# Two tiles of a layer project in turn and share one pass over the merge's and output's weights, with DMA transposes in all units

## The chip, the cores and the metric

The program runs on all 8 cores of one Trainium2 chip. Each core works on its own requests (two prompt sequences of 2048 tokens and four running streams of 64) and holds its own copy of the weights. The time is device microseconds of the slowest core; the profile is one execution, seen on that core.

## The reference

A hybrid encoder of two layers, each one mixer with two branches:

```python
h = rms_norm(x, norm_g) * (1 + scale) + shift            # scale, shift, gate from silu(c) @ w_ada + b_ada
u, v, z_a, q, f, i, z_b, g_a, g_b = split(h @ w_in)      # nine projections of width 1024
y_a = gelu(u) * (tril(W_s) layer_norm(gelu(v)) + b_s) * silu(z_a)          # chunks of 128 positions
# per head (8 heads, state 128x128): S_t = diag(f_t) S_{t-1} + k_t i_t^T,  o_t = S_t^T silu(q_t)
y_b = rms_norm_head(o) * silu(z_b)
m = sigmoid(g_a) * (y_a @ w_pa) + sigmoid(g_b) * (y_b @ w_pb)
x = x + gate * (m @ w_o)
# after both layers: y = rms_norm(x, final_g)
```

Outputs are y of prompts and streams, the new states, and the normalised v of the streams.

## The kernel before

**Units.** A core has nine tiles: eight of 512 prompt tokens (0 to 7) and the streams' 256 (8). A unit is one tile in one layer, (t, l). Their order (`UNITS`) is (0,0) (1,0) (0,1) (1,1) (2,0) (3,0) (2,1) (3,1) ... (6,0) (7,0) (6,1) (8,0) (7,1) (8,1): 18 units, 0 to 17.

**A unit.** The weights of a layer are 24 blocks of 1 MB in bf16. Blocks 0 to 13 are the projections: f and i interleaved (0 to 3), q (4, 5), z_b (6, 7), v (8, 9), u (10, 11), z_a (12, 13). Blocks 14 to 21 (`B_MRG`) are the merge, each with 128 columns of w_pa, w_pb, g_a and g_b; 22 and 23 (`B_O`) are w_o. A group of eight matmuls of 128x512 fills one of eight PSUM banks; banks are given out in turn, and a bank waits until its reader is done. The recurrence's score, state and output products stand between the groups of z_b, v and u (the function's `dense_order`, step i). Six further blocks per layer hold w_ada for scale, shift and gate; eight of them (`ADA`) are worked between the blocks of units 0 to 2, two, four and two.

**Weights.** Four buffers `wb` take the blocks in turn; block w+4 may be loaded when TensorE is done with block w. In its first uses a block comes from fp32 in HBM (`wall`) by a DMA that POOL issues and that casts (`casts`); at the use `kept_at` says SP stores the bf16 form in `wsc` (`keep`), and from then on SP loads that (`load`). There are 440 blocks, 136 of them casts. SP and POOL issue their DMAs in program order, between their other waits.

**Transposes.** The decayed keys kd of each head have to be transposed to tokens (kdT), and y_b from tokens to features (ybT). In units 0 to 7 TensorE does this (`kt`, `yT`) and DVE copies the result; from unit 8 (`by_dma`) SP issues DMA transposes, eight for kd (at load 8 and 10) and eight for y_b (at load 16). `kd` has room for four heads: POOL makes head 4 (`decayed`) when the first four transposes have landed.

**Norm.** The sum of squares of a unit's x is made by POOL in the merge of the unit before (`norm_sums`: eight squares, seven sums), with a cast between; TensorE adds over partitions (`stat`), ScalarE makes the root, DVE multiplies (`normed`) and ScalarE writes h (`h_chunk`). After layer 1, ScalarE squares x (`squares`), POOL adds (`quick_sums`), and DVE scales the tile in the projections of the next unit (`final`), from where SP stores it and loads the next x.

**DVE and POOL in the dense steps.** For a block of four heads POOL makes the root of the head norm and multiplies silu(z_b) (L1156, L1157, L1161), DVE multiplies o (`head_gate`, L925), then masks scores (`masked`) and updates the state; the next output product waits for those masks. Four more steps behind, LayerNorm, the spatial products and y_a follow.

## Time and profile before

| | |
|---|---|
| Median of 2 runs | 3333.6 us (3329.27 to 3337.93) |
| The profiled execution | 3335.82 us; its span on the slowest core 3334.3 |
| Spans of the eight cores | 3315.5 to 3334.3 us |
| Busy: TensorE, DVE, ScalarE, POOL | 95%, 62%, 49%, 44% of the span |
| HBM read, written | 648.82 MB, 78.64 MB |
| Chain that ended last | PE 67%, DMA 11%, ACT 6%, POOL 5%, DVE 5%, issue 5% |

The page cuts the span in 40 slices; TensorE's digits are 8 and 9 but for the first slice, the granted clock is at 9 (0.9 or more of 2.4 GHz) nearly throughout, and DMA engines are busy at 8 or 9 tenths in the first ten slices and 5 or 6 from the twentieth on. In the rows below a time is counted from the span's start. The units start at 46.8, 256.7, 467.0, 661.8, 868.8, 1058.3, 1240.7, 1428.1, 1616.4, 1796.9, 1975.1, 2153.3, 2337.7, 2518.2, 2696.5, 2874.3, 3007.1 and 3198.6 us.

### The profile page before, as it was taken

Reading aid. Unit: us, or ns where it says so; the run is one execution under the profiler, and the core shown is the slowest. Engines: PE = TensorE matmul, PEld = TensorE weight load, DVE = VectorE, ACT = ScalarE, POOL = GpSimd, SP = SyncE. Lnnn points to the kernel's source line nnn. Section 1 sums busy time; section 2 is a strip of 40 time slices with the busy share of each in tenths; the row PEclk is TensorE's granted clock in tenths of the full one; section 3 lists DMA queues with packets and bytes.
Section 4 is the critical chain, followed back from the end, with each engine's and each line's share of the span. In section 5 each row is a group of like instructions: output and inputs, shape, how many; then the busy total and the mean of one; then the engine's idle time right before and its main releaser. Section 6 shows DMA issues by size and latency. Waiting matters only on the chain.

```text
span 3334.3 us, 57099 instructions; the slowest of 8 cores (3315.5 to 3334.3 us)
## 1 busy us (share of the span) xinstructions
PE 3163.5 (95%) x18462; PEld 1579.7 (47%) x18462; DVE 2069.6 (62%) x3887; ACT 1630.8 (49%) x3978; POOL 1475.8 (44%) x1685
## 2 busy tenths in 40 slices
PE   4898899898999999999999999999999999989987
PEld 2444445344454544445454545444444445464446
DVE  4746557384675748485675757484747566556556
ACT  4524355272553537273544546373635364536363
POOL 3434616354452535445462525353643534353434
PEclk9999999999999999999999999999999999978999
DMA  8999968988788577777565545465555445795467
GB/s 158 193 191 177 193 142 144 199 168 202 170 206 204 169 191 176 174 200 204 181 196 164 148 157 164 150 198 165 171 177 171 152 162 167 218 269 164 146 221 247
DMA packets 170158, 604.29 MB, mean 181 GB/s; under 512 B 92176, under 2 KB 98704, under 8 KB 104720
## 3 DMA queue, kind: packets, MB, share of 16 engines
q1 hardware_dynamic: 148272, 445.44, 41.0%
q0 software_dynamic: 21600, 155.20, 27.7%
q8 instruction: 159, 2.61, 0.3%
q14 instruction: 127, 1.04, 0.1%
HBM read 648.82 MB, written 78.64 MB: 218 GB/s over the span
## 4 chain that ended last, share of the span: by engine, by line
PE 67%; DMA 11%; ACT 6%; POOL 5%; DVE 5%; issue 5%; POOLq 0%; DVEq 0%; SPq 0%; ACTq 0%
PE pb L406 46%; PE pb L413 15%; DMA sb_wb<-wall 8%; DMA sb_wb<-wsc 2%; POOL sb_xa L1038 2%; PE pb L500 1%; ACT sb_h L642 1%; DMA wsc<-sb_wb 1%; PE pb L511 1%; POOL sb_fr L1165 1%; PE pb L513 1%; POOL sb_fr L1115 1%; PE pb L475 1%; POOL sb_kd L1096 1%; DVE sb_x L831 1%
## 5 line engine op out<-in xcount | busy, mean ns | idle before, releaser
L406 PE MATMUL pb<-sb_h,sb_wb 128*128 128x512 bf16 (+1 forms) x6912 | 1521.7, 373 | 71.2 <-DMA sb_wb<-wall 41.3
L406 PEld LDWEIGHTS pb<-sb_h,sb_wb 128*128 128x128 bf16 x6912 | 674.4, 99 | 794.7 <-issue 133.0
L413 PE MATMUL pb<-sb_wb,sb_h 128*128 128x512 bf16 x3264 | 770.3, 387 | 28.5 <-DMA sb_wb<-wall 18.4
L998 DVE SCALAR_TENSOR_TENSOR sb_fr<-sb_fr,pb 128x512 f32<-128x512 f32 (+1 forms) x288 | 189.5, 658 | 660.0 <-PE pb L406 660.0
L770 ACT ACTIVATE sb_fr<-pb 128x512 f32<-128x512 f32 (+1 forms) x288 | 164.2, 573 | 726.6 <-PE pb L406 629.3
L413 PEld LDWEIGHTS pb<-sb_wb,sb_h 128*128 128x128 bf16 x3264 | 317.1, 99 | 396.4 <-issue 72.9
L1115 POOL TENSOR_TENSOR sb_fr<-sb_fr 128x512 f32<-128x512 f32 (+1 forms) x144 | 174.1, 1209 | 545.7 <-DVE sb_fr L863 545.7
L406 PE MATMUL pb<-sb_gu,sb_wb 128*128 128x512 bf16 (+1 forms) x1152 | 261.0, 370 | 3.6 <-DVE sb_gu L986 3.6
L406 PE MATMUL pb<-sb_kdT,sb_wb 128*128 128x512 bf16 (+1 forms) x1152 | 260.4, 369 | 0.0
L406 PE MATMUL pb<-sb_vtok,sb_wb 128*128 128x512 bf16 (+1 forms) x1152 | 242.3, 369 | 1.8 <-DVE sb_vtok L1000 0.3
L1165 POOL TENSOR_TENSOR sb_fr<-sb_fr,sb_gu 128x512 f32<-128x512 f32 (+1 forms) x144 | 161.0, 1119 | 179.0 <-ACT sb_fr L752 178.9
L1029 POOL DMA_DIRECT2D sb_wb<-wall x136 | 79.1, 583 | 356.2 <-PE pb L406 312.8
L1038 POOL TENSOR_TENSOR sb_xa<-sb_xa,sb_fr 128x512 f32<-128x512 f32 (+1 forms) x70 | 85.0, 1214 | 294.0 <-ACT sb_fr L654 285.1
L860 DVE TENSOR_TENSOR_SCAN sb_fr<-sb_rmask,sb_fr 128x512 f32<-128x512 bf16 (+1 forms) x144 | 189.3, 1315 | 33.4 <-ACT sb_fr L694 33.3
L762 ACT ACTIVATE sb_gu<-pb 128x128 f32<-128x128 f32 x544 | 142.8, 277 | 85.5 <-PE pb L513 79.2
L752 ACT ACTIVATE sb_fr<-pb 128x512 f32<-128x512 f32 (+1 forms) x144 | 82.5, 573 | 199.6 <-PE pb L406 166.4
L406 PEld LDWEIGHTS pb<-sb_gu,sb_wb 128*128 128x128 bf16 x1152 | 113.8, 99 | 127.9 <-issue 4.7
L642 ACT ACTIVATE sb_h<-sb_xn,sb_mod 128x512 bf16<-128x512 f32 (+1 forms) x192 | 118.8, 680 | 113.3 <-DVE sb_xn L824 113.2
L406 PEld LDWEIGHTS pb<-sb_vtok,sb_wb 128*128 128x128 bf16 x1152 | 112.9, 98 | 128.3 <-issue 10.2
L406 PEld LDWEIGHTS pb<-sb_kdT,sb_wb 128*128 128x128 bf16 x1152 | 113.6, 99 | 123.2
L1156 POOL TENSOR_SCALAR sb_ss<-sb_ss 128x4 f32<-128x4 f32 x136 | 28.5, 210 | 318.1 <-ACT sb_gu L762 317.7
L730 ACT ACTIVATE sb_Zb<-sb_S,sb_fac 128x128 bf16<-128x128 f32 x512 | 162.3, 390 | 2.1 <-DVE sb_S L920 1.6
(155 smaller groups left out, 4698.8 us busy)
## 6 DMA issues: line engine op xcount, KB each, us to landing
sb_wb<-wsc SPq DMA_DIRECT2D x304, 1024.0 KB, 6.0
sb_wb<-wall POOLq DMA_DIRECT2D x136, 1024.0 KB, 12.8
wsc<-sb_wb SPq DMA_DIRECT2D x48, 1024.0 KB, 8.8
yp<-sb_x SPq DMA_DIRECT2D x8, 2048.0 KB, 10.4
sb_x<-xp SPq DMA_DIRECT2D x7, 2048.0 KB, 14.0
sb_Bsp<-bspd SPq DMA_DIRECT2D x17, 512.0 KB, 8.1
sb_x<-xp POOLq DMA_DIRECT2D x1, 2048.0 KB, 12.7
sb_x<-spw POOLq DMA_DIRECT2D x1, 2048.0 KB, 19.6
```

Source lines behind the costliest of these rows:

```text
L406: ins = e.matmul(p_[:, :T], lhsT=w_[:, kc, j * 128:(j + 1) * 128], rhs=src[:, kc, :T], start=kc == 0, stop=kc == 7)
L413: ins = e.matmul(p_[:, :], lhsT=h_[:, kc, tb * 128:(tb + 1) * 128], rhs=w_[:, kc, :], start=kc == 0, stop=kc == 7)
L642: e.activation(out=hT[u % 2][:, c, c0:c1], in_=xn[:, c % 2, c0:c1], func=AF.Identity, scale=mod[:, l, 8 + c, sq_:sq_ + 1], bias=mod[:, l, ...
L730: e.activation(out=Zb[:, b % 2, h, :], in_=S[:, l, h, :], func=AF.Identity, scale=fac[:, h, b, 0:1]).then_inc(t_Zb.sem, 1)
L752: e.activation(out=E(k % 2)[:, :T], in_=pbank[where[("za", u, k)]][:, :T], func=AF.Silu)._wait_ge(full, nfull[("za", u, k)]).then_inc(t_z. ...
L762: e.activation(out=junk[n % 2][:, j * 128:(j + 1) * 128], in_=pbank[where[("o", u, n)]][:, j * 128:(j + 1) * 128], func=AF.Square, accum_o ...
L770: e.activation(out=gate[k % 4][:, :T], in_=pbank[where[("g", u, k)]][:, :T], func=AF.Tanh, scale=0.5)._wait_ge(full, nfull[("g", u, k)]).t ...
L860: e.tensor_tensor_scan(out=C(r)[:, :T], data0=rmask[:, 0:512] if q["p"] else rmask[:, 512:768], data1=E(r)[:, :T] if l else L(r)[:, :T], i ...
L998: e.scalar_tensor_tensor(out=gate[k % 4][:, :T], in0=gate[k % 4][:, :T], scalar=1.0, in1=pbank[where[("pm", u, k)]][:, :T], op0=ALU.add, o ...
L1038: e.tensor_tensor(out=xa[:, 0, :T], in0=xa[:, 0, :T], in1=C(c % 2)[:, :T], op=ALU.add)._wait_ge(t_xs.sem, t_xs.at(rnd, c + 1)).then_inc(t_ ...
L1115: e.tensor_tensor(out=W(r)[:, :T], in0=C(r)[:, :T], in1=W(r)[:, :T], op=ALU.subtract)._wait_ge(t_rel.sem, t_rel.at(u, s + 1)).then_inc(t_a ...
L1165: e.tensor_tensor(out=E(k % 2)[:, :T], in0=E(k % 2)[:, :T], in1=gu[:, k, :T], op=ALU.mult)._wait_ge(t_z.sem, t_z.at(u, k + 1)).then_inc(t_ ...
```

## The change

Units 0 to 11 form six groups of two (`GROUPS`), the tiles of one layer. A group runs the projections of its first unit, then those of its second, then one merge for both: each merge block is loaded once and used for the gates of both and then for both products, and both blocks of w_o are held while they serve both. Units 12 to 17 run as before. gu and kdT exist twice, and the merged rows of the second unit take itok's place. All eight modulation blocks stand in the first group's merge. All transposes of all units are DMA transposes issued by SP; the identity matrix and TensorE's transposes are gone. `kept_at` has new values: blocks 0 to 13 are cast in their first two to five uses, merge blocks in their first two (layer 0) or first (layer 1). Both programs have 136 casts of blocks; loads from `wsc` are 304 before and 244 now, stores to it 48 in both.

The norm of a group's second unit ("beside") moves into the projections of the first: POOL makes squares and sums on the even steps 0 to 14 and also the multiplication on steps 20 to 27, ScalarE h on 21 to 28. For the first unit of a layer-1 group ("fast") ScalarE squares x as the output products update it. For the first unit of a layer-0 group ("early") x is read from HBM into szb and ktl during the merge ahead, and its partner's into gu and kdT of the second side; x is read again later for the sum. After a layer-1 group two tiles wait for the final norm; both are scaled in the projections of the next unit, the first from step s = 5 on.

```diff
+GROUPS = [[u, u + 1] for u in range(0, 12, 2)] + [[u] for u in range(12, NU)]
...
+def weight_order():
+    out = []
+    for g, us in enumerate(GROUPS):
+        l = UNITS[us[0]][1]
+        for u in us:
+            out += [(l, b, u, None) for b in range(B_MRG)]
+        for b in range(B_MRG, B_ADA):
+            out.append((l, b, None, g))
...
-    if b % 2 and b >= 5:
-        return 0 if b >= 15 else 1
-    return 2 if b in (0, 2, 6, 10, 14, 18, 22) else 3
+    if b >= B_MRG:
+        return 1 - l
+    return 1 + (b + 1) % 4
...
-    nc = bass.Bass("TRN2", target_bir_lowering=False)
+    nc = bass.Bass("TRN2", target_bir_lowering=False, dynamic_dma_scratch_size=4096)
...
-                    if h >= 4 and not by_dma(u):
-                        kt(h - 4)
+                    if h == 4 and NORM[u] == "early":
+                        stat(("final", UNITS[u - 1][0]), 512)
...
+            def merge_both(g):
+                a, b = GROUPS[g]
+                for dc in range(8):
+                    w, w_ = weights()
+                    for u in (a, b):
+                        for j in range(2):
+                            gate_group(u, w_, 2 * dc + j)
+                    for u in (a, b):
+                        for j in range(2):
+                            merge_group(u, w_, 2 * dc + j)
+                    done(w)
+                    ada_block(g, dc)
...
+                    if beside and i % 2 == 0 and i < 16:
+                        norm_sums(u + 1, i // 2)
+                    if beside and 20 <= i < 28:
+                        normed(u + 1, i - 20)
...
+            def k_tokens(u, hf):
+                for h in range(4 * hf, 4 * hf + 4):
+                    e.wait_ge(t_kd.sem, t_kd.at(u, (h + 1) * (1 if shape_of(UNITS[u][0])["p"] else 2)))
+                    e.dma_start(out=kdTs[u % 2][:, :, h * 128:(h + 1) * 128], in_=kd[:, h % 4, :], transpose=True).then_inc(d_kt[hf].sem, 16)
...
+                    if i == 2 and second:
+                        y_features(u - 1)
...
+                    if i == 9 and NORM[u] == "early":
+                        store_y(UNITS[u - 2][0])
+                    if i == 12 and NORM[u] == "early":
+                        load_x(t)
+                    if i == 13 and NORM[u] == "early":
+                        store_y(UNITS[u - 1][0])
```

What stands on the engines, at three places. TensorE, the last steps of unit 0's projections and what follows (gu and vtok, kdT name y_a, v and y_b; L555 and L597 are the spatial product). Before:

```order
L406 MATMUL pb<-sb_h,sb_wb 128x512 x8
L555 MATMUL pb<-sb_WTs,sb_vtok 128x128 x4
L374 MATMUL pb<-sb_scb,sb_wb 128x6 x32
L406 MATMUL pb<-sb_h,sb_wb 128x512 x32
L406 MATMUL pb<-sb_gu,sb_wb 128x512 x8
L406 MATMUL pb<-sb_kdT,sb_wb 128x512 x8
```

and of the change:

```order
L471 MATMUL pb<-sb_h,sb_wb 128x512 x8
L597 MATMUL pb<-sb_WTs,sb_vtok 128x128 x4
L471 MATMUL pb<-sb_h,sb_wb 128x512 x16
L486 MATMUL pb<-sb_wb,sb_h 128x512 x8
L471 MATMUL pb<-sb_h,sb_wb 128x512 x8
```

Where the gates and products of the merge followed the last spatial product, f and i of unit 1 follow it now.

POOL, the dense steps of unit 0, from the head norm (L1156 to L1161, now L1358 to L1363) on. Before:

```order
L1156 TENSOR_SCALAR sb_ss<-sb_ss 128x4
L1157 TENSOR_TENSOR sb_rg<-sb_ss,sb_mhalf 128x4
L1161 TENSOR_TENSOR sb_xn<-sb_szb,sb_rg 128x512
L1029 DMA sb_wb<-wall 128x4096
L1156 TENSOR_SCALAR sb_ss<-sb_ss 128x4
```

and of the change:

```order
L1225 DMA sb_wb<-wall 128x4096
L1260 TENSOR_TENSOR sb_xa<-sb_x 128x512
L1262 TENSOR_TENSOR sb_xa<-sb_xa 128x512
L1260 TENSOR_TENSOR sb_xa<-sb_x 128x512
L1262 TENSOR_TENSOR sb_xa<-sb_xa 128x512
L1358 TENSOR_SCALAR sb_ss<-sb_ss 128x4
L1359 TENSOR_TENSOR sb_rg<-sb_ss,sb_mhalf 128x4
L1363 TENSOR_TENSOR sb_xn<-sb_szb,sb_rg 128x512
L1225 DMA sb_wb<-wall 128x4096
L1260 TENSOR_TENSOR sb_xa<-sb_x 128x512
L1262 TENSOR_TENSOR sb_xa<-sb_xa 128x512
```

A square and a sum of the next unit's norm now stand ahead of the head norm and between its blocks.

SP, from unit 0's offsets on. Before:

```order
L1230 DMA bspd<-sb_Bsp 128x1024
L1230 DMA bspd<-sb_h 128x1024 x2
L1230 DMA bspd<-sb_xa 128x1024
L1232 DMA sb_x<-xp 128x4096
L1198 DMA wsc<-sb_wb 128x4096 x5
```

and of the change:

```order
L1483 DMA sb_kdT<-spw 128x2048
L1455 DMA_TRANSPOSE sb_kdT<-sb_kd 128x4x128 x8
L1518 DMA bspd<-sb_Bsp 128x1024
L1518 DMA bspd<-sb_h 128x1024 x2
L1518 DMA bspd<-sb_gu 128x1024
L1464 DMA_TRANSPOSE sb_kdT<-sb_szb 128x4x128 x8
L1432 DMA wsc<-sb_wb 128x4096
L1455 DMA_TRANSPOSE sb_kdT<-sb_kd 128x4x128 x4
```

SP now issues sixteen transposes in each unit, between its stores and loads, where it had none before unit 8.

## Rows read from the trace of the kernel before

**Rows 1.** The page: the span, and the busy time of the engines.

```profile
span 3334.3 us, 57099 instructions; the slowest of 8 cores (3315.5 to 3334.3 us)
...
PE 3163.5 (95%) x18462; PEld 1579.7 (47%) x18462; DVE 2069.6 (62%) x3887; ACT 1630.8 (49%) x3978; POOL 1475.8 (44%) x1685
```

**Rows 2.** Busy time by stretch: all engines, TensorE clock, DMA share, GB/s.

```profile
core 6: us, PE busy (x) PEld busy (x) DVE busy (x) ACT busy (x) POOL busy (x), PEclk, DMA share, GB/s
46.80:2448.10 2401.30, 2321.07 (x13389) 1126.47 (x13390) 1535.73 (x2791) 1181.46 (x2860) 1099.99 (x1242) 0.99 0.72 178
46.80:178.90 132.10, 122.42 (x808) 61.85 (x809) 100.54 (x211) 67.24 (x185) 67.42 (x84) 0.97 0.94 175
178.90:256.70 77.80, 72.44 (x330) 31.78 (x327) 31.30 (x43) 18.15 (x27) 25.41 (x27) 0.98 1.01 195
256.70:395.90 139.20, 121.58 (x865) 63.16 (x864) 90.89 (x178) 67.31 (x185) 67.93 (x85) 0.94 0.99 185
...
661.80:788.50 126.70, 117.14 (x739) 59.18 (x739) 97.63 (x185) 79.83 (x202) 69.90 (x88) 0.96 0.93 193
788.50:868.80 80.30, 72.14 (x323) 32.09 (x324) 27.91 (x39) 21.18 (x32) 23.77 (x23) 0.96 0.65 158
868.80:987.10 118.30, 114.49 (x740) 58.28 (x738) 93.86 (x179) 69.47 (x190) 66.48 (x81) 0.99 0.84 210
...
1058.30:1170.50 112.20, 112.05 (x737) 57.41 (x736) 88.25 (x170) 66.22 (x184) 59.66 (x72) 1.00 0.62 175
...
1796.90:1904.90 108.00, 108.00 (x673) 54.03 (x672) 78.71 (x155) 66.44 (x184) 56.71 (x67) 1.00 0.54 152
1904.90:1975.10 70.20, 70.11 (x326) 31.72 (x324) 32.04 (x50) 18.63 (x28) 20.03 (x16) 1.00 0.47 164
```

**Rows 3.** Waits of TensorE: us in total, times, longest.

```profile
PE pb L406 <- DMA sb_wb<-wall: 41.3, 20, 5.8
PE pb L406 <- DMA sb_wb<-wsc: 21.5, 7, 8.1
...
PE pb L413 <- DMA sb_wb<-wall: 18.4, 6, 4.4
```

**Rows 4.** Groups of TensorE: its own transposes (count, busy us, mean ns, idle).

```profile
L449 PE MATMUL pb<-sb_identb,sb_kd 128*128 128x128 bf16 x256 | 25.0, 220 | 3.7 <-POOL sb_kd L1096 2.7 <-DVE sb_kdT L887 0.6
L524 PE MATMUL pb<-sb_identb,sb_szb 128*128 128x128 bf16 x256 | 17.4, 223 | 0.0
```

**Rows 5.** The page, DMA queues: packets, MB, share of sixteen engines.

```profile
DMA packets 170158, 604.29 MB, mean 181 GB/s; under 512 B 92176, under 2 KB 98704, under 8 KB 104720
...
q1 hardware_dynamic: 148272, 445.44, 41.0%
q0 software_dynamic: 21600, 155.20, 27.7%
```

**Rows 6.** DMA issues: count, KB each where known, us to landing.

```profile
sb_kdT<-sb_kd SPq DMA_TRANSPOSE x80, 2.5
...
sb_identb<-identb SPq DMA_DIRECT2D x1, 32.0 KB, 24.2
```

**Rows 7.** Timelines of POOL and DVE in unit 9, and two POOL lines (ns min/median/max).

```profile
1854.97 1.04 POOL L1161 TENSOR_TENSOR sb_xn<-sb_szb,sb_rg 128x512 f32<-128x512 bf16 x1
...
1856.12 0.69 DVE L925 TENSOR_TENSOR sb_szb<-pb,sb_xn 128x512 bf16<-128x512 f32 x1 [2.11 <-POOL sb_xn L1161]
...
L1061 POOL TENSOR_TENSOR sb_xa<-sb_x x128: 607/1039/1537, 181.0 to 3144.3; 128x512 f32<-128x512 f32 x120, 128x256 f32<-128x256 f32 x8
...
L1063 POOL TENSOR_TENSOR sb_xa<-sb_xa x119: 721/1266/1797, 183.6 to 3145.0; 128x512 f32<-128x512 f32 x105, 128x256 f32<-128x256 f32 x14
```

**Rows 8.** Timelines of TensorE and SP in unit 9.

```profile
1852.12 3.62 PE L413 MATMUL pb<-sb_wb,sb_h 128*128 128x512 bf16 x16
...
1861.42 3.62 PE L413 MATMUL pb<-sb_wb,sb_h 128*128 128x512 bf16 x16
...
1844.11 5.12 SPq L1248 DMA_TRANSPOSE sb_kdT<-sb_kd  x4
```

More of the change, by code:

```diff
@@ L49 @@
 NU = len(UNITS)
+GROUPS = [[u, u + 1] for u in range(0, 12, 2)] + [[u] for u in range(12, NU)]
+GROUP_OF = {u: g for g, us in enumerate(GROUPS) for u in us}
+SIDE = {u: k for us in GROUPS for k, u in enumerate(us)}
+NORM = {0: "first"}
+for _u in range(1, NU):
+    if _u >= 14:
+        NORM[_u] = "plain"
+    elif SIDE[_u] or _u == 13:
+        NORM[_u] = "beside"
+    else:
+        NORM[_u] = "fast" if UNITS[_u][1] else "early"
+QUICK = [("norm", 0)]
+for _g, _us in enumerate(GROUPS):
+    if UNITS[_us[0]][1] == 1:
+        QUICK += [("final", UNITS[_u][0]) for _u in _us]
+    elif len(_us) == 2:
+        QUICK.append(("norm", _us[0] + 2))
+RSTDS = [("norm", 0)]
+for _u in range(1, NU):
+    RSTDS.append(("norm", _u))
+    if NORM[_u] == "early":
+        RSTDS += [("final", UNITS[_u - 2][0]), ("final", UNITS[_u - 1][0])]
+    elif _u > 12 and UNITS[_u - 1][1] == 1:
+        RSTDS.append(("final", UNITS[_u - 1][0]))
+RSTDS.append(("final", NPT))
+QUICK_ADDS = {tag: 6 if tag[0] == "norm" and tag[1] else 7 for tag in QUICK}
 def shape_of(t):
@@ L1012, in dve_prog @@
+            for g, us in enumerate(GROUPS):
+                for u in us:
+                    projections(u)
+                if len(us) == 2:
+                    merge_both(g)
+                else:
+                    merge_alone(g)
             final(8, 0, 8)
@@ L1015, in pool_prog @@
             nxt = [0]
-            def casts(u, i):
-                w = pos[(u, i)] if i >= 0 else first_w[u] - 1
-                if w + 1 < len(order) and order[w + 1][1] >= B_ADA:
-                    w += 1
-                for w in range(nxt[0], min(w + NW, len(order) - 1) + 1):
-                    l, b = order[w]
-                    if is_cast(unit_w[w], b):
-                        if w >= NW:
-                            e.wait_ge(full, used[w - NW])
-                            if w - NW in kept:
-                                e.wait_ge(*kept[w - NW])
-                        e.dma_start(out=wb[w % NW][:, :, :].rearrange("p a b -> p (a b)"), in_=wall[l, b]).then_inc(d_p[w % NW], 16)
-                    nxt[0] = w + 1
@@ L1067, in pool_prog, with projections @@
                 e.dma_start(out=ada_land[b], in_=wall[0, B_ADA + b]).then_inc(d_ada[b], 16)
-            casts(0, -1)
-            quick_sums(("norm", 0), 512)
-            for u, (t, l) in enumerate(UNITS):
+            casts(-1)
+            quick_sums(("norm", 0), 512, in_frames)
+            def projections(u):
+                t, l = UNITS[u]
                 q = shape_of(t)
@@ L1249, in sp_prog @@
-                    if i == 16 and by_dma(u):
-                        NS = 2 * q["NB"]
-                        e.wait_ge(full, nfull[("U", u, NS - 1, 0 if q["p"] else 1)])
-                        for k in range(NS):
-                            b, hf = k // 2, k % 2
-                            e.wait_ge(t_yb.sem, t_yb.at(u, k + 1))
-                            e.dma_start(out=ybT[:, 4 * hf:4 * hf + 4, b * 128:(b + 1) * 128], in_=szb[:, b, hf * 512:(hf + 1) * 512], transpose=True).then_inc(d_yT, 16)
@@ L1277, in sp_prog @@
                         e.dma_start(out=sp_out[l, q["seq"]], in_=S[:, l]).then_inc(d_sp[l], 16)
-                    load(2 if i in ADA.get(u, {}) else 1)
+                    load(2 if (g, i - 14) in ADA else 1)
+            for g, us in enumerate(GROUPS):
+                for u in us:
+                    projections(u)
+                merge(g)
             for k in range(2):
```

790 lines of the change are left out of this document (485 added, 305 removed).

## The prediction

> **What bounds the kernel now.** I read five views in this order. The page's first part: TensorE is busy 95% of the span, no other engine above 62% [rows 1], so a change pays only through TensorE's own work, the waits before it, or its clock. Second, busy time by stretch, with the stretches cut where a unit's projections (14 weight blocks) and its merge and output (10 blocks) begin [rows 2]. The undisturbed stretches are those of unit 9: 108.0 us of projections, 70.2 us of merge. From the first unit's start to the end of unit 12's projections there are 13 projections and 12 merges: 13 x 108.0 + 12 x 70.2 = 2246.4 us would do; the row says 2401.3. So 154.9 us are to be had in the part that the change touches; what lies behind (unit 12's merge and five units) stays as it is, 3334.3 - 2448.1 = 886.2 us, and so do the 46.8 us ahead.
>
> Where do the 154.9 us lie? Three merges, the first of them unit 0's (7.6 us too long) and the last unit 3's (10.1), are 25.5 too long, the other nine together about 2: 27.7 in all. The rest, 127.2, is in projections: units 0, 1, 3 and 4 have 24.1, 31.2, 18.7 and 10.3. Unit 5 is 4.2 us over with no idle time: that is TensorE's own transposes, which units 0 to 7 have; the two groups are 42.4 us busy [rows 4], partly overlapped, so 8 x 4.2 = 33.6 us of the path. About 9 us of the rest is work that stays (the spatial offsets' products and the modulation's products in units 0 to 2).
>
> Third, who TensorE waited for: weights cast from fp32, 41.3 + 18.4 us, and weights already in bf16, 21.5 us [rows 3]. Each wait also lowers the clock: unit 1's projections have a mean of 0.94, that is about 8 us on top of 17.6 idle [rows 2]. The DMA share says why: 0.94, 0.99 and 0.93 in the projections of units 0, 1 and 3 and 1.01 in unit 0's merge; it is 0.54 in unit 9.
>
> **The change part by part.**
> *Fewer weights.* One pass over the ten blocks serves two tiles in six groups, so 60 of 440 loads go. But the order of the two programs shows 136 casts in each (SP's loads from the bf16 copy fall from 304 to 244): what goes is the cheap kind, and mostly where the queues have room. Prices [rows 5]: the casting queue spent 27.7% of 3334.3 = 924 us on 155.2 MB, 5.95 us per MB, so 6.2 us of all sixteen engines for a cast block of 1.05 MB; the other queue 41.0% on 445.4 MB, 3.07 us per MB, 3.2 us for a bf16 block. Moreover the casts move: 98 of 128 now fall in projections, where it was 84.
>
> *Merges.* A block now feeds 13.7 us of TensorE instead of 6.8. The fullest merge has 18 casts, 112 us in 148 us of work. POOL's norm sums, which stood between the casts of a merge, are gone from the first of them. I let the 25.5 us of the three merges go, keep the 2 of the others, and put back 8 us for the eight modulation products, now all in the first merge, and 6 for the six group ends, where the next norm waits for squares: merges 27.7 to 16. **Gain 12.**
>
> *TensorE's transposes go.* **Gain 33.6.** In their place DVE does the eight multiplications as in unit 9, whose stretch shows that this costs TensorE nothing.
>
> *Projections against DMA.* Demand per unit, against 108 us: unit 0: 14 casts 87, offsets' source, x and the four stores of the offsets 19, eight k transposes. What a transpose costs the engines no row shows; 16 of them in unit 9 lie within a share of 0.54, and it is between 0 and the 1.28 us at which SP issues them one after another (four in 5.12 us, [rows 8]); I take 0.8. Unit 0 then needs 113. Unit 1: 87 + three kept blocks 10 + both kinds of transposes 13 = 110. Unit 2: 95. Unit 3: 110. Unit 4: 11 casts 68, 3 loads and 4 stores 22, two y tiles stored 13, x read twice 13, transposes 6: 122. Units 5, 6 and 8 each 95 to 98. Units 0, 1 and 3 now had 0.93 to 0.99 and lost 20, 27 and 15 us beyond the transposes. As unit 1 loses its four modulation blocks (25 us of casts) I let units 0 to 3 be 20, 16, 4 and 10 us over 108, unit 4 its 14 us overrun plus clock and the waits below, 22, and units 5 to 12 together 30. Bounds: 0 for all waits if prefetch covers them, and twice unit 1's 27 for the worst pair.
>
> *The next norm beside the projections.* POOL gets 15 operations on the even steps and 8 more behind. The place is tight. For a block of heads POOL works until 1856.01; DVE waited 2.11 us for it, multiplies until 1856.81 and makes the masks behind it, about 1 us, for products at 1861.42 [rows 7, 8]: some 3.5 us of slack. TensorE's two steps take 4.65 us [rows 8]; a square and a sum are 1.04 + 1.27 and the gaps, 2.5 us of POOL, so a pair of steps becomes 4.9. POOL falls 2 to 3 us behind and DVE with it: I take 1.5 us per first unit (seven), and about 6 in units 4, 8 and 12, where DVE also has two final norms. This is in the 22 and the 30 above.
>
> The page "SBUF — State Buffer" of the Trainium skill (section on the shared port) says that a DVE operation with two SBUF inputs and a GpSimd operation that reads SBUF lock each other out. Here the square took 1.04 us as a rule and 1.54 at most [rows 7], so 0.5 us at each collision; by the rule, all 15 colliding, a first unit would lose up to 7 us more, and seven of them 50; that would be 3345, and I give it 0.03, inside the first case's upper end.
>
> *Sum.* Projections 127.2 to 20 + 16 + 4 + 10 + 22 + 30 = 102: gain 25, the transposes' 33.6 included (the rest becomes 9 worse, for transposes, moved casts and double reads of x in full projections). With the merges' 12: 37. The profiled span 3334.3 minus 37 = 3297; the runs' median is 3333.6, so I say **3295 us**, 1.2% less.
>
> **The rivals.**
> *Slower: transposes starve behind casts.* TensorE's identity matrix is a load of 128 rows of 256 bytes, 32 KB. Beside the casts at the start it landed after 24.2 us, where a transpose in the late units took 2.5 [rows 6]. So a small transfer moves one record for each 8 KB record of a cast, eight per engine in 6.2 us. A transpose has some 500 to 600 records (92,176 under 512 bytes, 152 transposes): over 30 per engine, 25 us beside unbroken casts instead of 2.5. In units 0 to 3 casts are nearly unbroken. Then POOL stands before kd's fifth head until four transposes have landed, issues no cast meanwhile, and TensorE waits for the second four: about 12 us (two casts in flight), and about as much before y_a for the eight of y. 25 us per unit full of casts; units 4 to 8 count with their share of casts (11 + 7 + 11 + 7 + 3 of 14), 6.8 units in all: 170 us, less some 45 us of weight waits that fall into the same time. 3295 + 125 = 3420. It decides from about 13 us per unit (then no gain is left). Against it: nothing before shows transposes beside casts, and a crossbar transfer may move several rows in a turn; then 3 to 5 us each, little over the 2.5 of the late units, which hold nothing up. If an engine took several of a transpose's records for each record of a cast, it would pass in about two turns of 6.2 us, half the price: 3295 + 60 = 3355.
>
> The page "DMA: Bandwidth & Descriptors" of the Trainium skill (section "Queues, rings and completion order") says that an engine drains a whole packet, typically 9 to 17 descriptors, before it turns to the next queue. The start of the trace cannot tell it from one record each, since both give a step of 6.2 us; by that rule of the Trainium skill the half price would be the right one.
>
> *Faster: nothing waits for weights.* If the prefetch of four blocks and a merge with slack ahead of each pair suffice, projections keep 9 us of work and about 25 for POOL, DVE and the two busiest units: 127 to 34, a gain of 93, with the merges 105: 3230. For it: unit 4 at a share of 0.84 idled only 4 us [rows 2]. Against: the casts crowd into projections, and slack from a merge is worth four blocks at most.
>
> *The change does nothing that can be measured.* The bf16 loads saved lie where nothing waits and the new ones where all waits: 3334. It is the upper part of the first case.
>
> **How the numbers follow.** Likeliest case 0.45, its own range 3255 to 3345; starving 0.35, of which 0.10 at half price, 3345 to 3450 with its middle at 3400; no waits 0.20, 3215 to 3265. Within 2% (3267 to 3400; about what a measurement of this kernel can tell) lie nearly all of the first and half of the second, with 0.50. Faster 0.30: the third and the first's lower end. Slower 0.20. Range 3235 to 3410 leaves out a tenth on each side.
>
> **What would show it.** Projections of unit 9 at 108 us and of unit 5 without its 4.2 us: transposes. Merges of pairs at 140 to 150 us and no wait for weights in them. In units 0 to 4 DMA shares above 0.9 and waits for sb_wb<-wall in projections only: my case; TensorE waiting for sb_kdT or DVE for sb_kdT<-sb_szb, with landings above 10 us: the rival; shares under 0.85: the faster one. TensorE waiting for DVE's sb_ATs or sb_szb in even units: the POOL term. I am wrong if pairs of late units (8 to 11) are longer than 2 x 108 + 140 by more than 15 us.

## The result, and the profile after

The changed kernel takes 3704.1 us (median of 11 runs, 3688.6 to 4002.1; before 3339.2 in 10 runs beside it): 10.9% slower, ratio 1.1088 (1.1046 to 1.113). The forecast was 3295 us, with a range of 3235 to 3410. In some executions one half of the chip has a lower clock: the ratios, and the times of before given beside a run, leave these out, and the four kernels of one set, in which cores 0 to 3 were low throughout, are compared by the slowest of cores 4 to 7.

First the page of the changed kernel, the lines that answer to [rows 1, 5].

```profile
span 3700.2 us, 55851 instructions; the slowest of 8 cores (3636.9 to 3700.2 us)
...
PE 3173.1 (86%) x17956; PEld 1561.3 (42%) x17956; DVE 2004.4 (54%) x3767; ACT 1665.9 (45%) x4022; POOL 1529.0 (41%) x1713
...
DMA packets 231865, 566.96 MB, mean 153 GB/s; under 512 B 160800, under 2 KB 167328, under 8 KB 172448
...
q1 hardware_dynamic: 210128, 410.29, 40.3%
q0 software_dynamic: 21456, 153.10, 25.3%
```

TensorE is busy as long as before, 3173 us for 3163 (without its 512 transposes, at a mean granted clock of 0.94 for 0.98), and the span is 366 us longer. The casts are as many as before (153 MB for 155) and the other queue moved less (410 MB for 445), but in 61,856 more packets, 160,800 of the 231,865 under 512 bytes, as there are 280 transposes for 152. Now the busy time by stretch, as in [rows 2]: first the whole of units 0 to 12 without unit 12's merge; then the projections of units 0 and 1 and their common merge, those of units 2 and 3 and their merge, those of unit 5, and what follows unit 12's projections.

```profile
core 1: us, PE busy (x) PEld busy (x) DVE busy (x) ACT busy (x) POOL busy (x), PEclk, DMA share, GB/s
47.10:2817.20 2770.10, 2348.97 (x12884) 1114.68 (x12885) 1472.39 (x2671) 1223.14 (x2911) 1166.73 (x1282) 0.93 0.68 142
47.10:205.30 158.20, 125.32 (x682) 59.36 (x683) 96.06 (x189) 75.14 (x195) 92.41 (x102) 0.89 0.78 151
205.30:356.20 150.90, 115.39 (x676) 56.37 (x673) 83.64 (x166) 69.39 (x188) 69.40 (x85) 0.88 0.83 129
356.20:527.00 170.80, 148.96 (x905) 70.28 (x902) 56.26 (x95) 33.02 (x52) 18.45 (x25) 0.93 0.79 124
527.00:692.90 165.90, 116.95 (x676) 57.01 (x675) 82.39 (x156) 84.88 (x207) 89.67 (x103) 0.86 0.73 97
692.90:865.60 172.70, 116.23 (x676) 56.00 (x674) 85.47 (x170) 78.97 (x200) 67.54 (x85) 0.84 0.97 118
865.60:1021.30 155.70, 141.53 (x647) 63.49 (x645) 59.73 (x85) 36.46 (x58) 38.79 (x37) 0.96 0.71 172
1182.30:1323.20 140.90, 115.20 (x675) 55.39 (x673) 85.09 (x167) 70.28 (x189) 68.36 (x81) 0.90 0.83 147
2817.20:3700.20 883.00, 818.21 (x4946) 442.39 (x4943) 523.18 (x1073) 426.16 (x1087) 348.25 (x412) 0.96 0.58 189
```

The part that the change touches grew from 2401.3 to 2770.1 us, by 368.8; what lies behind it is 883.0 us for 886.2. Added up over all 13, the projections are 1851.5 us for 1531.2 (320.3 more), and the merges of the six pairs 918.6 for 870.1 (48.5 more). In unit 2's projections, which are 165.9 us for 116.8, the DMA engines are less busy than before (0.73 for 0.81); in unit 3's, 172.7 for 126.7, they are at 0.97, but move 118 GB/s for the 193 of [rows 2]. In both less is moved in more time, so the sum of bytes is not what the units wait for. TensorE's waits (total, times, longest):

```profile
PE pb L552 <- DMA sb_kdT<-sb_kd: 157.6, 13, 26.7
PE pb L486 <- DMA sb_wb<-wall: 92.5, 13, 20.8
PE pb L471 <- DVE sb_fr L1137: 65.2, 6, 27.6
```

and those of POOL and DVE on transposes:

```profile
POOL sb_kd L1301 <- DMA sb_kdT<-sb_kd: 184.6, 9, 39.8
...
DVE sb_kdT L1128 <- DMA sb_kdT<-sb_szb: 93.2, 10, 34.2
```

Against [rows 3] the wait for kdT is new (157.6 us), and so is that for DVE's L1137, which frees a bank only after DVE has waited for the transposes of y_b. Waits for cast blocks at L486 grew from 18.4 to 92.5 us (with those at L471, from 59.7 to 114.6), as casts are issued by POOL, and POOL stood 184.6 us before kd's fifth head. The transposes of kd (L1455), issue to landing, in units 0 to 7 and then from unit 9 on (both min/median/max):

```profile
DMA to landing us min/median/max: 2.4/13.6/50.1
```

```profile
DMA to landing us min/median/max: 2.4/2.4/9.0
```

In [rows 6] the median was 2.5 us. Unit 2 shows the cost in one place. From the first of its eight transposes to the last SP needs 69.67 us, where it took 5.12 for four in unit 9 [rows 8]:

```profile
556.19 69.67 SPq L1455 DMA_TRANSPOSE sb_kdT<-sb_kd  x8
```

The fourth alone took 12.3 us to issue and landed 50.1 us after its issue. Most of the rest is no issuing: SP stands before the fifth, whose head POOL has not made, as POOL itself stands 39.83 us until the fourth has landed:

```profile
616.90 1.04 POOL L1301 TENSOR_TENSOR sb_kd<-sb_ktl,sb_fac 128x512 bf16<-128x512 bf16 x1 [39.83 <-DMA sb_kdT<-sb_kd]
```

### The profile page after: what moved, and what is told of

Read it like the earlier page. It is cut to its first block, busy times and chain, and to the rows that moved or that the text cites. A ratio compares the mean times of both kernels' runs of the same rounds, so it can differ in the third digit from the quotient of the medians.

```text
span 3700.2 us, 55851 instructions; the slowest of 8 cores (3636.9 to 3700.2 us)
## 1 busy us (share of the span) xinstructions
PE 3173.1 (86%) x17956; PEld 1561.3 (42%) x17956; DVE 2004.4 (54%) x3767; ACT 1665.9 (45%) x4022; POOL 1529.0 (41%) x1713
## 2 busy tenths in 40 slices
DMA packets 231865, 566.96 MB, mean 153 GB/s; under 512 B 160800, under 2 KB 167328, under 8 KB 172448
## 3 DMA queue, kind: packets, MB, share of 16 engines
q14 instruction: 127, 1.04, 0.1%
## 4 chain that ended last, share of the span: by engine, by line
PE 50%; POOL 12%; DMA 10%; issue 7%; ACT 7%; SPq 6%; DVE 6%; another core or an unknown queue 1%; POOLq 0%; DVEq 0%; ACTq 0%
PE pb L471 38%; PE pb L486 9%; DMA sb_kdT<-sb_kd 6%; SPq L1455 3%; DMA sb_wb<-wall 3%; SPq L1464 3%; POOL sb_fr L1367 2%; DVE sb_fr L1025 1%; POOL sb_kd L1301 1%; POOL sb_xa L1260 1%; POOL sb_xa L1268 1%; POOL sb_xa L1262 1%; POOL sb_xn L1363 1%; ACT sb_fr L795 1%
## 5 line engine op out<-in xcount | busy, mean ns | idle before, releaser
L471 PE MATMUL pb<-sb_h,sb_wb 128*128 128x512 bf16 (+1 forms) x6912 | 1513.9, 372 | 127.7 <-DVE sb_fr L1137 65.2
L471 PEld LDWEIGHTS pb<-sb_h,sb_wb 128*128 128x128 bf16 x6912 | 672.9, 99 | 858.8 <-issue 182.8
L486 PE MATMUL pb<-sb_wb,sb_h 128*128 128x512 bf16 x3264 | 788.4, 395 | 112.2 <-DMA sb_wb<-wall 92.5
L486 PEld LDWEIGHTS pb<-sb_wb,sb_h 128*128 128x128 bf16 x3264 | 323.6, 101 | 513.0 <-issue 185.0
L471 PE MATMUL pb<-sb_gu,sb_wb 128*128 128x512 bf16 (+1 forms) x1152 | 261.8, 371 | 7.2 <-DVE sb_gu L1140 7.2
L471 PE MATMUL pb<-sb_kdT,sb_wb 128*128 128x512 bf16 (+1 forms) x1152 | 260.1, 369 | 0.0
L1367 POOL TENSOR_TENSOR sb_fr<-sb_fr,sb_gu 128x512 f32<-128x512 f32 (+1 forms) x144 | 173.7, 1209 | 205.4 <-ACT sb_fr L863 205.2
L1301 POOL TENSOR_TENSOR sb_kd<-sb_ktl,sb_fac 128x512 bf16<-128x512 bf16 x128 | 159.3, 1254 | 184.6 <-DMA sb_kdT<-sb_kd 184.6
L552 PE MATMUL pb<-sb_itok,sb_kdT 128*128 128x128 bf16 x576 | 59.3, 232 | 187.4 <-DMA sb_kdT<-sb_kd 157.6
L1086 DVE SCALAR_TENSOR_TENSOR sb_S<-sb_S,sb_fac,pb 128x128 f32<-128x128 f32 x528 | 148.1, 342 | 127.3 <-PE pb L552 123.9
L1234 POOL TENSOR_TENSOR sb_xa<-sb_xa,sb_kd 128x512 f32<-128x512 f32 x60 | 76.2, 1270 | 333.6 <-ACT sb_kd L750 329.1
L1025 DVE TENSOR_TENSOR_SCAN sb_fr<-sb_rmask,sb_fr 128x512 f32<-128x512 bf16 (+1 forms) x144 | 190.2, 1321 | 35.3 <-ACT sb_fr L798 35.2
L1091 DVE TENSOR_TENSOR sb_szb<-pb,sb_xn 128x512 bf16<-128x512 f32 x136 | 92.5, 680 | 189.1 <-POOL sb_xn L1363 189.1
L1140 DVE TENSOR_TENSOR sb_gu<-sb_fr 128x512 bf16<-128x512 f32 (+1 forms) x144 | 136.3, 946 | 75.5 <-POOL sb_fr L1367 73.5
L471 PEld LDWEIGHTS pb<-sb_gu,sb_wb 128*128 128x128 bf16 x1152 | 113.5, 99 | 132.8 <-issue 12.1
```

What stands on the lines that cost most here:

```text
L471: ins = e.matmul(p_[:, :T], lhsT=w_[:, kc, j * 128:(j + 1) * 128], rhs=src[:, kc, :T], start=kc == 0, stop=kc == 7)
L486: ins = e.matmul(p_[:, :], lhsT=h_[:, kc, tb * 128:(tb + 1) * 128], rhs=w_[:, kc, :], start=kc == 0, stop=kc == 7)
L1025: e.tensor_tensor_scan(out=C(r)[:, :T], data0=rmask[:, 0:512] if q["p"] else rmask[:, 512:768], data1=E(r)[:, :T] if l else L(r)[:, :T], i ...
L1086: e.scalar_tensor_tensor(out=S_, in0=S_, scalar=f_, in1=pbank[where[("U", u, k, sub)]][:, i * 128:(i + 1) * 128], op0=ALU.mult, op1=ALU.ad ...
L1140: e.tensor_tensor(out=gus[u % 2][:, fc, :T], in0=C(fc % 2)[:, :T], in1=E(fc % 2)[:, :T], op=ALU.mult)._wait_ge(t_s.sem, t_s.at(u, fc + 1)) ...
L1301: e.tensor_tensor(out=halves(kd[:, h % 4, :]), in0=halves(ktl[:, h, :]), in1=fac[:, h, :, 4:6].unsqueeze(3).to_broadcast([128, 4, 2, 64]), ...
```

## Experiments

**Undo one half of the change: TensorE transposes in units 0 to 7, pairs kept.** The identity matrix, `kt`, `yT` and their copies on DVE are back; POOL makes heads 4 to 7 at the place of before.

```diff
+def kd_dma(u):
+    return u >= 8
+def y_dma(u):
+    return u >= 8
...
+                    if h >= 4 and not kd_dma(u):
+                        kt(h - 4)
...
+                    if n in (NS + 2, NS + 3) and i % 2 == 0 and not y_dma(u):
+                        for h in range(4):
+                            yT(4 * (n - NS - 2) + h)
```

> The changed kernel with TensorE's transposes and the identity matrix back in units 0 to 7, all else kept (pairs, casts, norm beside the projections). Theory A: the 369 us over before go but the 4.2 us per unit for the transposes stay, and my other terms hold: 3295 + 34 = about 3330 us (3290 to 3370), no wait of TensorE for weights above what before had. Theory B: 3600 us or more.

Measured: 3401.1 us, ratio 1.0228 (1.0205 to 1.0251), 71 more than my 3330. Before is at 3323.6 beside it, where the ratio of the changed kernel, 1.1088, would make 3685. So 284 of some 361 us come from the DMA transposes and 77 from the pairs (by the medians of all runs, 3704 and 3328, it is 303 and 73). Its merges of the first and second pair and its projections of units 8, 10 and 12:

```profile
301.70:448.00 146.30, 146.30 (x904) 69.80 (x902) 51.83 (x84) 33.30 (x52) 18.31 (x25) 1.00 0.80 133
693.10:834.20 141.10, 140.09 (x648) 63.36 (x646) 54.10 (x74) 36.77 (x58) 38.55 (x37) 1.00 0.77 180
1624.30:1759.40 135.10, 116.73 (x677) 56.79 (x676) 95.97 (x166) 79.94 (x203) 94.18 (x94) 0.94 0.76 217
2010.30:2138.30 128.00, 113.95 (x675) 55.76 (x674) 82.02 (x156) 84.14 (x206) 83.13 (x91) 0.95 0.57 164
2393.70:2520.60 126.90, 113.79 (x678) 56.00 (x677) 93.72 (x165) 78.61 (x201) 89.42 (x89) 0.97 0.63 203
```

The merges are what was hoped for: 146.3 and 141.1 us with 1 us of waiting at most (148.9 and 158.3 before), 849.3 for all six pairs, 20.8 less than before. The projections are 93.5 us longer, and most of it lies where neither weights nor transposes were short before: units 8, 10 and 12 take 135.1, 128.0 and 126.9 for 110.3, 108.1 and 110.3.

**Do that half alone: the kernel before with DMA transposes in all units.**

```diff
-    return u >= 8
+    return u >= 0
...
-        d_kt = [tick(f"d_kd_tok{i}", 0, 4, first=8, step=16) for i in range(2)]; d_yT = sem("d_y_feat")
+        d_kt = [tick(f"d_kd_tok{i}", 4, 4, step=16) for i in range(2)]; d_yT = sem("d_y_feat")
```

> The kernel before, its order of units and weights untouched, with DMA transposes in units 0 to 7 too (280 transposes for 152). Theory A (each 256 B record of a transpose gets one turn beside an 8 KB record of a cast, so transposes land 20 to 38 us late where casts run, and POOL, DVE and TensorE wait): the same stalls appear without any pairs: 3334 - 34 + some 200 to 300 = 3500 to 3600 us, TensorE waiting for sb_kdT<-sb_kd by over 100 us. Theory B (pairs, double x reads and the norm beside the projections make the waits, transposes are only late because the engines that feed them are): 3300 to 3350 us, no landing over 10 us.

Measured: 3546.9 us (one run), 223 more than the 3323.6 beside it. Waits of TensorE and POOL:

```profile
PE pb L500 <- DMA sb_kdT<-sb_kd: 128.4, 12, 23.2
POOL sb_kd L1096 <- DMA sb_kdT<-sb_kd: 119.4, 6, 37.5
```

The same waits without any pair (DVE's for y_b is 134.5 us), and the projections of units 0 to 3 are 666.2 us for 514.8. Theory A stands as to the cause and the place of the waits; its count of records is tried next. The loss fades as the casts do: unit 4 is 125.4 us (118.3 before), unit 8 and later as before.

**Is it the number of records? Plain copies in place of the transposes,** in pieces of 256 bytes and in rows of 1 KB. Both leave the transposition out.

```diff
-                    e.dma_start(out=kdTs[u % 2][:, :, h * 128:(h + 1) * 128], in_=kd[:, h % 4, :], transpose=True).then_inc(d_kt[hf].sem, 16)
+                    e.dma_start(out=kdTs[u % 2][:, :, h * 128:(h + 1) * 128], in_=kd[:, h % 4, :].rearrange("p (b t) -> p b t", b=4)).then_inc(d_kt[hf].sem, 16)
...
-                    e.dma_start(out=kdTs[u % 2][:, :, h * 128:(h + 1) * 128], in_=kd[:, h % 4, :], transpose=True).then_inc(d_kt[hf].sem, 16)
+                    e.dma_start(out=kdTs[u % 2][:, h % 4, h // 4 * 512:(h // 4 + 1) * 512], in_=kd[:, h % 4, :]).then_inc(d_kt[hf].sem, 16)
```

(the first for 256 bytes, the second for 1 KB; y_b alike)

> The changed kernel with each DMA transpose replaced by a plain DMA copy at the same place, of the same tile into the same tile in pieces of 256 bytes (512 of them); the transposition is left out. Theory A in its form 'one record, one turn': landings stay over 20 us beside casts and the time stays at 3600 to 3700 us. Rival A2, the crossbar form of the transfer itself is what starves or holds the queue: copies land in 5 us and the time is 3280 to 3340 us.

> As the copies of 256 bytes, but in rows of 1 KB (128 per tile, 8 per DMA engine); the transposition is left out. Theory A: 8 turns beside 8 KB records are about 5 us, landings 5 to 8 us, time 3280 to 3340 us. If not the number of records but SP's place in the program or the bytes matter: 3600 us or more.

Measured: 3508.8 us with 256 bytes (mean of two runs), 3474.6 with 1 KB (one). Neither form of the theory holds as I put it. Issue to landing of kd's copies in units 0 to 3, of 256 bytes and then of 1 KB:

```profile
DMA to landing us min/median/max: 2.3/9.5/41.1
```

```profile
DMA to landing us min/median/max: 2.0/9.1/35.2
```

The transposes of these units have 16.1 us in the median and 50.1 at most. A quarter of the records brings the longest from 41.1 to 35.2 us and the time down by 34. Without any transposes or copies in units 0 to 7 the pair kernel would be at 3375 to 3388 (TensorE's transposes off, 1.6 to 3.3 us a unit by the kernels with casts once, below). So of some 300 us up to 3685, about 90 to 100 are paid by any transfer at that place of SP's queue beside casts, even one of eight records per engine; 34 by the number of records; and 176 by the transposing form. That form also takes the engines' time. The non-cast queue in the stretch up to unit 8, with transposes (1870.9 us) and then with 256-byte copies of the same bytes (1689.1 us):

```profile
q1 hardware_dynamic: 83744, 120.08, 31.3%
```

```profile
q1 hardware_dynamic: 81696, 120.08, 21.8%
```

That is 586 us for 368: 1.7 us of all sixteen engines more for each of 128 transposes. From unit 8 on, with hardly a cast, it is 904 us for 863 (50.7% of 1782.2 and 48.6% of 1775.1), 0.3 us for each of 152. It also holds SP: on the page's chain of work SP's issuing has 6% of the span (some 220 us) with transposes and 2% (70) with 256-byte copies. How the 176 us divide between the two was not tried.

How a copy stands behind casts can be read too. In unit 2 of the 256-byte kernel POOL issued a cast at 558.58 us and SP, with nothing of its own under way, a copy at 558.71; issue to landing of the cast and then of the copy:

```profile
DMA to landing us min/median/max: 8.9/8.9/8.9
```

```profile
DMA to landing us min/median/max: 9.2/9.2/9.2
```

The copy lands 0.4 us behind the cast, and so did eight of the ten copies of units 0 to 7 that SP issued in such a place (within 1 us, after 8.2 in the median). The copy has 32 records per engine, and at one for each record of a cast it would have needed some 25 us. So a copy passes as a whole once a cast has passed, and the long landings are those of copies behind others in SP's queue.

**Take away the casts, keep the transposes.** Each block is cast in its first use only: 56 casts for 136, and as many stores as before.

```diff
 def kept_at(l, b):
-    if b >= B_MRG:
-        return 1 - l
-    return 1 + (b + 1) % 4
+    return 0
```

> The changed kernel with each block cast in its first use alone (48 + 8 casts instead of 136), stored then and loaded in bf16 from the second use on; DMA transposes everywhere as changed. Theory A (transposes starve beside casts): from unit 3 on nothing is cast, their kd transposes land within 5 to 10 us a piece, units 3 to 8 (172.7, 161.0, 140.9, 159.3, 124.3, 138.3 us) fall to 112 to 128 and the third pair's merge from 170 to 141; units 0 and 2 get up to 20 us longer: 3460 to 3520 us. Rival (they starve beside any 8 KB records or because of their number): 3640 us or more.

By the slowest of cores 4 to 7 (median over the runs): before 3322.9 us, this 3450.7. That is about 230 us less than the changed kernel, whose cores 4 to 7 took up to 3681.9 in its profile, and a little under the 3460 to 3520 that I gave. Projections of units 0, 1, 2, 3 and 5, and then kd's transposes in units 3 to 7:

```profile
46.50:227.40 180.90, 122.32 (x682) 58.16 (x683) 93.59 (x188) 74.35 (x193) 88.31 (x98) 0.87 0.92 214
227.40:339.60 112.20, 109.41 (x676) 53.49 (x674) 85.95 (x167) 69.70 (x189) 64.54 (x75) 1.00 0.51 151
509.30:660.50 151.20, 119.47 (x675) 57.21 (x674) 82.36 (x156) 84.95 (x207) 88.40 (x100) 0.90 0.92 203
660.50:775.30 114.80, 109.58 (x677) 53.63 (x675) 85.57 (x170) 78.73 (x200) 61.54 (x74) 1.00 0.52 141
1064.00:1176.70 112.70, 109.53 (x675) 53.51 (x673) 87.06 (x171) 69.80 (x189) 63.83 (x72) 1.00 0.49 144
```

```profile
DMA to landing us min/median/max: 2.4/2.4/6.1
```

Units 1, 3 and 5, in which nothing is cast, fall from 150.9, 172.7 and 140.9 us to 112.2, 114.8 and 112.7; their loads in bf16 are 8 KB records too and hold no transpose up (median 2.4 us, longest 6.1). Unit 0, with 14 casts and 14 stores, rises from 158.2 to 180.9; unit 2, with as many, falls from 165.9 to 151.2, and its longest landing from 50.1 to 22.2. Casts are the partner; the rival falls.

**Which transposes? kd by TensorE, y_b by DMA in all units.**

```diff
+def kd_dma(u):
+    return u >= 8
+def y_dma(u):
+    return u >= 0
```

> The pair kernel with only the keys kd transposed by TensorE in units 0 to 7; y_b by DMA in all units. Of the 303 us between the changed kernel and the pair kernel with all of TensorE's transposes, this tells the share of the two sets: POOL stands before kd's fifth head, nothing but ScalarE and DVE wait for y_b. If kd is most of it: 3401 - 17 for the y_b transposes saved + 40 to 80 = 3425 to 3465 us. If both count alike: 3530 to 3560 us. If y_b is harmless: 3385 us.

Measured: 3507.1 us (one run), 176.0 above before beside it, where the pair kernel with TensorE's transposes is 77.5 above: 98 more, between my forecasts. Both sets count: about a third of the 284 us is y_b's, which leaves two thirds to kd (kd alone by DMA was not run). I had taken y_b for nearly harmless since only the start of the merge needs it, but DVE works in order, and the spatial offsets' results behind its wait hold PSUM banks:

```profile
PE pb L483 <- DVE sb_fr L1189: 100.2, 8, 29.8
```

**Why are the pairs' first units long? Less of POOL's norm.** Of the 15 operations for the next tile's norm, 11 work on 16 columns (unit 1's norm is whole), so the scale of that norm comes from the first chunk alone.

```diff
+                if NORM[u] == "beside" and u > 1 and c:
+                    T = 16
...
+                    if NORM[u] == "beside" and u > 1:
+                        n = 512 if c < 4 else 16
+                        e.tensor_tensor(out=xa[:, 0, :n], in0=xa[:, 0, :n], in1=xa[:, 0 if c < 4 else 1, :n], op=ALU.add)._wait_ge(*ns_at(u, 2 * c)).then_inc(s_ns, 1)
+                        return
```

> The pair kernel with TensorE's transposes (3401 us), with most of POOL's work on the next unit's norm taken out: of its 15 operations per tile beside the projections (from unit 2's partner on) 11 work on 16 columns instead of 512, the sum is made of the first chunk alone, and the order of operations is kept. Theory P (POOL falls behind, and DVE's masks and TensorE's next output product with it): the first units of the groups, 126.5, 132.4, 127.5, 135.1, 128.1, 126.9 us now, lose 10 to 15 us each, the whole 60 to 90: 3310 to 3340 us. Theory S (SP stands at stores of cast blocks before it issues transposes, DVE's final norms, weights): under 15 us gained, 3385 us or more.

Measured on cores 4 to 7: 3374.3 us against 3399.8 for the whole norm (span of that kernel, on another chip). The gain of some 26 us lies between the theories. Projections of units 8, 10 and 12:

```profile
1610.90:1741.50 130.60, 115.64 (x666) 56.84 (x677) 95.56 (x166) 80.28 (x203) 83.62 (x94) 0.93 0.77 223
1991.80:2116.90 125.10, 111.61 (x662) 55.51 (x674) 82.51 (x156) 84.44 (x207) 72.81 (x91) 0.96 0.57 166
2372.20:2492.60 120.40, 111.37 (x664) 55.17 (x676) 93.49 (x165) 78.68 (x201) 78.57 (x89) 0.99 0.65 214
```

They are 4.5, 2.9 and 6.5 us shorter, and still 10 to 20 over before. Other waits are in them. One is at the step where POOL turns to the multiplication: ScalarE loads a table for the root and another behind it for u's gelu, POOL stands 5.25 us for the root, and DVE 6.21 us for the last block of the head norm, which stands behind the multiplication on POOL (ScalarE, then DVE, unit 10):

```profile
2092.92 1.28 ACT L752 ACT_TABLE_LOAD   x1
...
2095.49 1.28 ACT L896 ACT_TABLE_LOAD   x1
```

```profile
2099.47 0.69 DVE L1138 TENSOR_TENSOR sb_szb<-pb,sb_xn 128x512 bf16<-128x512 f32 x1 [6.21 <-POOL sb_xn L1426]
```

TensorE waits 2.9 us for it in all seven first units; the row is of the pair kernel with the whole norm:

```profile
PE pb L631 <- DVE sb_vtok L1155: 20.1, 7, 2.9
```

The Trainium skill puts a change of ScalarE's table set at 1283 ns ("ScalarE activation tables: per-element evaluation and per-set limits", section "What a function is on this engine"), and the rows have 1.28 us twice.

**Move that multiplication behind the last block.**

```diff
-                    if beside and 20 <= i < 28:
-                        normed(u + 1, i - 20)
+                    if beside and 22 <= i < 30:
+                        normed(u + 1, i - 22)
```

> The pair kernel with TensorE's transposes (3401 us), with POOL's eight multiplications of the next norm at the dense steps 22 to 29 instead of 20 to 27 and ScalarE's h at 23 to 30. Theory W: POOL stands before the multiplication at step 20 until ScalarE has made the root (two table loads of 1.28 us), the last block of the head norm stands behind it, and each of the seven first units loses 2.9 us at the spatial product and about as much at half clock: 20 to 40 us gained, 3360 to 3380 us, and the wait of TensorE for sb_vtok is gone from the seven units. Rival: the wait only moves on (to the start of the partner's projections, where h is now two steps later): 3395 us or more.

Measured: 3395.4 us, ratio 1.0196 (1.0175 to 1.0217). That is 5 us less than 3401.1, or 11 by the ratios, whose intervals overlap: at most a small gain, and the rival holds. TensorE's wait for sb_vtok is gone and another stands in its place, at the partner's first projection, as h now comes two steps later:

```profile
PE pb L483 <- ACT sb_h L775: 17.9, 8, 2.5
```

**Pairs with every block cast once.** The `kept_at` of above, TensorE's transposes in units 0 to 7.

> The pair kernel with TensorE's transposes in units 0 to 7 and each block cast once. Weight waits (about 50 us on 19 waits) vanish in units 3 to 7 and grow in units 0 and 2; SP no longer stands at a store before unit 8's and 10's transposes: 3350 us (3330 to 3390). If POOL's norm alone makes the first units long: 3385 to 3400.

Measured: 3400.0 us on cores 4 to 7, no change from 3399.8. Units 3 to 7 did gain (123.4 to 114.3 in unit 5, 125.9 to 117.1 in unit 7), and so did units 8 and 10, which had three casts each beside their DMA transposes (127.2 and 119.2 for 135.1 and 128.0); units 0 and 2 and the first merge lost as much (165.6, 134.7 and 153.4 us for 139.3, 126.5 and 146.3).

**The kernel before with every block cast once.**

> The kernel before with each block cast once. The demand of unit 0 rises to 14 casts and 14 stores (132 us of DMA in 108 us of work), and so in unit 2 and in both merges; units 1, 3 and 4 to 7 shed casts and, with them, about 75 us of their excess: 3320 us (3280 to 3370).

Measured: 3354.0 us for 3322.9 on cores 4 to 7, 31 us slower; I had forecast 3320, a small gain, and though 3354 lies in the range that I gave, the direction was wrong. Units 1 and 3 gained 23 and 11 us, but unit 0, unit 2 and the merges behind them lost more. Here casts spread over the uses are worth their higher cost.

**Pairs only where weights are short.** Units 0 to 3 paired, every unit from 4 on alone.

```diff
-GROUPS = [[u, u + 1] for u in range(0, 12, 2)] + [[u] for u in range(12, NU)]
+GROUPS = [[u, u + 1] for u in range(0, 4, 2)] + [[u] for u in range(4, NU)]
...
-    if _u >= 14:
+    if _u >= 6:
         NORM[_u] = "plain"
-    elif SIDE[_u] or _u == 13:
+    elif SIDE[_u] or _u == 5:
```

> Pairs in units 0 to 3 only, every unit from 4 on alone as in the kernel before, TensorE's transposes in units 0 to 7, the multiplications two steps later. From the two traces: units 0 to 3 with their merges took 822.0 us before and 787.6 in the pair kernel, while units 4 to 12 lost 108 us by pairing: 3334 - 34 = 3300 us, less some 6 for the later multiplications and plus up to 15 for unit 4, whose norm is made early: 3280 to 3320 us. If the gain of the first pairs was only casts moved to later units: 3330 us or more.

Measured: 3362.4 us, ratio 1.0097 (1.0081 to 1.0114), 42 above the top of what I gave. Its trace names the places: unit 4's merge, and the projections of units 8 and 10.

```profile
960.80:1056.40 95.60, 73.34 (x319) 31.49 (x322) 29.90 (x39) 12.98 (x21) 9.41 (x13) 0.96 1.01 220
1629.30:1749.80 120.50, 110.81 (x664) 55.49 (x675) 85.85 (x165) 69.00 (x189) 66.25 (x75) 0.96 0.73 202
1998.20:2122.00 123.80, 109.79 (x661) 55.01 (x672) 79.84 (x158) 76.10 (x196) 57.68 (x70) 0.94 0.64 163
```

Unit 4's merge has ten casts and a DMA share of 1.01; units 8 and 10 have three casts each, which the new `kept_at` left there, beside their DMA transposes.

**The same with those casts moved.**

```diff
 def kept_at(l, b):
     if b >= B_MRG:
-        return 1 - l
-    return 1 + (b + 1) % 4
+        return 0 if l or b % 2 else 1
+    return 1 + (b + 1) % 3
```

> As the kernel with pairs in units 0 to 3 (3362 us), with the last casts moved: in its trace unit 4's merge had ten casts (95.6 us for 70.2), and units 8 and 10 had each three casts beside DMA transposes (120.5 and 123.8 us for 110.3 and 108.1, TensorE 21 us in wait for sb_kdT<-sb_kd). Now no block is cast after unit 7, and merge blocks at even numbers in layer 0 alone are cast twice. If transposes beside casts are what cost there, units 8 and 10 fall to 110 and 108 us, and unit 4's merge to 75 to 85: 3362 - 10 - 15 - 15 = 3322 us (3300 to 3335), 0 to 1% faster than before. If the two units were long for another reason (SP's place, the layer's order), they stay over 118 us: 3345 us or more.

Measured: 3297.5 us, before 3324.2 beside it, ratio 0.9921 (0.9906 to 0.9935): 0.8% faster than before, and the time below the 3300 to 3335 that I gave.

```profile
46.10:835.30 789.20, 752.47 (x4500) 367.00 (x4501) 493.06 (x890) 378.36 (x899) 376.82 (x435) 0.99 0.79 161
1592.90:1703.20 110.30, 109.07 (x675) 54.47 (x674) 85.80 (x161) 69.03 (x189) 65.09 (x73) 1.00 0.60 187
```

Units 0 to 3 with their merges take 789.2 us where before took 822.0 (46.8 to 868.8). Unit 4's merge falls to 72.0 us. Units 8 and 10 are back at 110.3 and 108.1, so three casts had cost 10 and 16 us there (in the pair kernel 8 and 9, as above). The kernel before with the casts in this new order was not run, so how much of the 0.8% is the pairs' and how much the order's is open.

## Why the prediction was wrong

**What bounds the kernel.** The reading held: the 154.9 us over the floor, their places, and that a pair's merge has slack. None of it bore on what decided.

**Fewer weights, merges (gain 12).** With TensorE's transposes the six pairs' merges are 20.8 us shorter than before: more than forecast. In the changed kernel they are 48.5 longer, since the transposes of the second unit's y_b land while its merge waits to begin.

**TensorE's transposes go (gain 33.6).** Not given back. In units without casts, DMA transposes make a unit 1.6 to 3.3 us shorter (unit 3: 114.8 for 118.1 us, unit 5: 112.7 for 114.3, both with casts once), not 4.2.

**Projections against DMA: the step that failed.** I priced a transpose by engine time, 0.8 us each, and let the unit's sum of demand (113 us in unit 0) decide. The projections are 320 us longer where I said 25 shorter. Of that 227 are the DMA transposes' (1851.5 less 1624.7 in the pair kernel). Landing time was the price: a median of 13.6 us and up to 50.1 in units 0 to 7, with POOL, and so the casts, standing behind it. I had this mechanism as a rival with a chance of 0.35 and chose against it because no row showed transposes beside casts, though a 32 KB load of 256-byte rows that took 24.2 us beside casts stood in [rows 6]. That row was the nearest one and should have carried the forecast.

**The rival's size.** Its waits came where it put them, before kd's fifth head, at kdT and before y_b. But it gave 25 us per unit full of casts and 3420 us at full price, and the chance of 0.35 ended at 3450; in the kernel before with DMA transposes alone, units 0 to 3 lost (666.2 - 514.8 + 339.3 - 307.3) / 4 = 46 us each, and the TensorE transposes' time had been saved besides. One record per turn is not the law either: a quarter of the records moved the longest landing from 41.1 to 35.2 us only, and a copy alone in SP's queue landed right behind one cast. This goes with the Trainium skill's rule of whole packets ("DMA: Bandwidth & Descriptors", section "Queues, rings and completion order"), beside which I had put the half price of 3355. That price is still farther off than 3420, as no rule per turn sizes the transposes: in unit 2 the second, third and fourth, issued within 5 us of one another, landed after 27.8, 40.1 and 50.1 us, and two casts issued among them after 46.3 and 47.3, where the median cast took 10. It is also summed too high in its own terms: half of 170 less the 45 us of weight waits is 40, not 60.

**The next norm beside the projections (1.5 us per first unit).** Undersized: the sums cost 2.9 us in unit 10, where I had 1.5, and 4.5 and 6.5 in units 8 and 12, where I had 6 for the sums and two final norms together; the place of the multiplication cost 2.9 more. I had compared POOL's work with TensorE's period from the first head norm on, and left out the four steps before it, where four heads of kd and four squares with their sums make POOL late at the start. That DVE and GpSimd lock each other out, the rule of the Trainium skill that I weighed ("SBUF — State Buffer"), was no more to be seen in the squares than before: one took 1.04 us in the median and 1.48 at most in the pair kernel, 1.04 and 1.54 before [rows 7].

**Where casts end.** I counted the new casts by unit, three in unit 8 among them, and gave them engine time only. They are what put casts and DMA transposes side by side in units 8 and 10, which before never met. The sign that I named for being wrong came: units 8 and 9 with their merge took 388.9 us and units 10 and 11 383.4, for 356 and the 15 that I allowed.

**What stays open.** Of the 77 us of pairing, 26 are the norm's sums, 5 to 11 its multiplication's place, and 17 the casts in units 8 and 10; the rest (DVE's two final norms, the second reads of x, less slack ahead of the weights in units 4 to 7) was not taken apart. Nor was why transposes beside casts take the engines and SP longer than copies do. And that it is the cast in POOL's transfers is not shown apart from their coming on a second queue: no run loads bf16 blocks through POOL, and the units without casts also had a lower DMA share (0.51 in unit 1, for 0.83).
